# Sliding-window attention probabilities turned by VectorE and a DRAM scratch instead of TensorE

## The chip, the cores and the metric

The kernel runs on one core of a Trainium2 chip. Its time is the device time of one execution in microseconds (us). Before the change it is 2295.64 us, the median of 3 runs (2295.2 to 2296.63). The engines are PE (TensorE, matmuls), DVE (VectorE), ACT (ScalarE), POOL (GpSimd) and SP (SyncE, which here issues every DMA).

## The reference

Two blocks of two layers each work on x of 256 x 1024 in float32. Block 1 (retention, chunk attention, differential attention, gated merge, feed-forward network) isn't touched by the change. Each layer of block 2 is feed-forward, a mixing stage, feed-forward, and a gated embedding. The change lies in the mixing stage, whose second branch is sliding-window attention with 16 query heads of width 64 over 4 key/value heads:

```python
u = rmsnorm(h, mix_norm); z = u @ w_in            # convolved q/k, v, gates, i/f, a_q, a_k, a_v, g_m, g_a
hm = head_rmsnorm(mlstm_chunkwise(mq, mk, mv, ig, lf), ...) * sigmoid(m_o)
aq = head_rmsnorm(a_q.reshape(b, t, 16, 64), a_q_norm); ak = head_rmsnorm(a_k..., a_k_norm)
# swa_gqa_sinks, queries in 2 blocks of 128, causal window of 128:
scores = where(valid, (q @ k.T) * 64**-0.5, -inf)
mx = maximum(max(scores), sink); pr = exp(scores - mx)
den = sum(pr) + exp(sink - mx);  ha = (pr / den) @ v
merged = sigmoid(g_m) * (hm @ w_branch_m) + sigmoid(g_a) * (ha @ w_branch_a)
h = h + merged @ w_out
```

## The kernel before, in words

**Weights.** All weights come as a stream of units of 128 x 1024 floats. SP loads unit u + 13 into one of 13 `raw` buffers once PE has done unit u (L1177). ACT copies a unit rounded to fp32r into `wh` (step `hi`, L1372, 10 buffers), DVE subtracts to `wl` (step `lo`, L1602), and PE multiplies three times (high x high, low x high, high x low: L2113, L2117, L2118, or L2100 to L2102 for chunks in feature form). A unit of 512 columns is 12 matmuls, one in feature form is 24 matmuls of 256 columns. Results gather in four PSUM banks, in two pairs; a chunk may start once the pair's last chunk has been taken out of it (semaphores `d_done`). Two more banks (`TB`) take transposes and every second head's scores, one (`SB`) scores, one (`OB`) attention outputs.

**Order.** A planner (`plan_net`) writes one list of steps, and each engine walks it in order and issues its own part of each step. In the mixing stage of block 2 (`plan_block2`) a list of dense steps (56 weight units, with the conv, gate and merge steps that take out their banks) is woven with a list of side steps (the attention and the recurrent branch). `weave` reads a string of digits: the i-th says how many weight units go between two side steps. A side step's place, in what follows, is the number of units ahead of it. `place_splits` then sets each unit's `hi` ten units ahead of PE and its `lo` nine. Units 0 to 3 are the chunks conv 0 and conv 1, 4 to 7 a value chunk, 8 to 11 conv 2 and 3, 12 to 15 a value chunk, 16 to 19 conv 4 and 5, 20 to 23 a gate, 24 to 27 conv 6 and 7, 28 to 31 a gate, 32 to 39 gates of the attention branch, 40 to 47 its output product.

**A conv chunk** is taken out by ACT (a tap into `mT`, L1485) and by DVE (six multiply-adds, L1892), and only then are its banks free.

**The attention of block 2.** Heads go in pairs. `aa_s` makes the scores of two heads on PE (L2234, L2237: one head on the upper, one on the lower half of the rows), DVE adds the mask and takes the maximum (L1989, L1991) and works out the bias (L1998 to L2002), ACT takes the exponentials with their sums in place in `Pn` (L1558), all under one step. `even` works out the reciprocal of the sum on DVE (L1742, L1744), and ACT scales the probabilities in place (L1384, four instructions). `probs_T`, once for each head, is three PE transposes of `Pn` (L2160) into a `TB` bank and an ACT copy to `PT` (L1447). `aa_pv` multiplies with the values (L2249, L2251), and `o_split` splits four heads' output. The function `heads` lays these steps out; block 1 uses it too. The places of `aa_s` are 6, 8, 12, 16, 19, 23, 27 and 32, those of `aa_pv` 12, 16, 19, 23, 27, 32, 37 and 38, and the 16 `probs_T` of a layer lie at 10, 11, 14, 15, 17, 18, 20, 21, 24, 25, 31, 31, 34, 35, 37, 37. The `aa_pv` of one pair stands beside the `aa_s` of another in six places; `m_rows` (38) starts the recurrent branch.

**The scratch.** Some operands (q, k and others) are transposed without PE: DVE transposes 32 x 32 blocks (step `block`, L1628), SP writes them out with four DMAs (`out`, L1190), waits for them and reads them back in another order (`back`, L1194), and ACT copies them to where PE reads them (`copy`, L1393). The query half `aq1` is blocked right after its chunk, ahead of the woven stretch, its `out` goes ahead of it too, and its `back` is at place 3. At place 1 stand `m_log` and `a_sum` (sums of squares, L1923), the second of which ends with the reciprocal root on DVE (L1583 to L1594, 13 small instructions, each waiting for the one before).

## Time and profile before

| | before |
|---|---|
| median of the runs | 2295.64 us |
| profiled execution, its own time | 2293.15 us |
| its span | 2291.4 us |
| PE busy | 2278.3 us (99%) |
| DVE busy | 1533.0 us (67%) |
| ACT busy | 1232.8 us (54%) |
| POOL busy | 134.6 us (6%) |
| granted TensorE clock | 1.0 |

A row of the page or of a timeline names the engine, the line of the kernel, the output and inputs, and its time. Matmul records overlap, since matmuls are pipelined: the time that one costs is the distance between two starts, not its length. The span is the time between first and last instruction of the profiled execution. Idle time of an engine stands in brackets with what ended it; "issue" means that the profile shows no releaser.

### The profile page before, as it was taken

How to read it: one execution, taken by the hardware profiler on the slowest of the kernel's cores; microseconds unless marked ns; L12 is line 12 of the kernel's file. 1: busy time of each engine (PE TensorE's matmuls, PEld its weight loads, DVE VectorE, ACT ScalarE, POOL GpSimd, SP SyncE). 2: the span in 40 equal slices, each digit the busy share in tenths (PEclk: the TensorE clock that was granted, in tenths of full speed). 3: DMA queues.
4: the chain of work that ended last, by engine and by line, in shares of the span. 5: the costliest groups of instructions: out<-in, count | busy, mean ns of one | idle time of the engine just before them, and what ended most of it. 6: DMA issues, size and time to landing. Idle time of an engine off the chain costs nothing.

```text
span 2291.4 us, 30120 instructions
## 1 busy us (share of the span) xinstructions
PE 2278.3 (99%) x11144; PEld 1902.6 (83%) x11144; DVE 1533.0 (67%) x2411; ACT 1232.8 (54%) x1890; POOL 134.6 (6%) x141
## 2 busy tenths in 40 slices
PE   9999999999999999999999999999999999999999
PEld 8887888888888888888888888888888888888887
DVE  6667786566687866676487666664765687657654
ACT  6556444445555444355467754554544477645443
POOL 3140000013220000000000000000000000000000
PEclk9999999999999999999999999999999999999999
DMA  8556568756485587487564444875677564456772
GB/s 337 197 181 257 192 230 293 225 184 211 148 293 192 184 278 240 164 274 248 188 232 154 165 153 160 270 244 195 220 239 239 180 221 157 148 175 204 233 238 87
DMA packets 179857, 483.08 MB, mean 211 GB/s; under 512 B 20480, under 2 KB 65152, under 8 KB 178688
## 3 DMA queue, kind: packets, MB, share of 16 engines
q1 hardware_dynamic: 179712, 481.16, 62.8%
q8 instruction: 90, 1.47, 0.3%
q14 instruction: 55, 0.45, 0.1%
HBM read 452.24 MB, written 28.84 MB: 210 GB/s over the span
## 4 chain that ended last, share of the span: by engine, by line
PE 94%; DVE 3%; DMA 1%; ACT 1%; issue 1%; SPq 0%; DVEq 0%; ACTq 0%
PE bank L2113 28%; PE bank L2118 27%; PE bank L2117 27%; PE bank L2160 2%; PE bank L2100 2%; PE bank L2101 2%; PE bank L2102 2%; DMA raw<-in_weights 1%; DVE wl L1602 1%; PE bank L2249 1%; PE bank L2211 0%; PE bank L2182 0%; PE bank L2234 0%; ACT wh L1372 0%; SPq L1190 0%
## 5 line engine op out<-in xcount | busy, mean ns | idle before, releaser
L1372 ACT ACTIVATE wh<-raw 128x1024 fp32r<-128x1024 f32 (+1 forms) x778 | 813.6, 1051 | 774.7 <-PE bank L2118 684.1
L1602 DVE TENSOR_TENSOR wl<-raw,wh 128x1024 fp32r<-128x1024 f32 (+1 forms) x778 | 932.7, 1229 | 271.0 <-ACT wh L1372 267.8
L2113 PE MATMUL bank<-wh,xh 128*128 128x512 f32 (+1 forms) x2102 | 825.8, 393 | 5.3 <-issue 4.0
L2118 PE MATMUL bank<-wh,xl 128*128 128x512 f32 (+1 forms) x2102 | 815.9, 388 | 0.0
L2117 PE MATMUL bank<-wl,xh 128*128 128x512 f32 (+1 forms) x2102 | 814.9, 388 | 0.0
L2113 PEld LDWEIGHTS bank<-wh,xh 128*128 128x128 f32 x2102 | 394.7, 188 | 86.9 <-issue 7.8
L2118 PEld LDWEIGHTS bank<-wh,xl 128*128 128x128 f32 x2102 | 394.5, 188 | 81.1
L2117 PEld LDWEIGHTS bank<-wl,xh 128*128 128x128 f32 x2102 | 394.9, 188 | 77.1
L2113 PE MATMUL bank<-wh,act_h 128*128 128x512 f32 x528 | 205.9, 390 | 0.0
L2118 PE MATMUL bank<-wh,act_l 128*128 128x512 f32 x512 | 199.3, 389 | 0.0
L2117 PE MATMUL bank<-wl,act_h 128*128 128x512 f32 x512 | 199.3, 389 | 0.0
L2113 PEld LDWEIGHTS bank<-wh,act_h 128*128 128x128 f32 x528 | 99.1, 188 | 20.4
L2118 PEld LDWEIGHTS bank<-wh,act_l 128*128 128x128 f32 x512 | 96.1, 188 | 20.1
L2117 PEld LDWEIGHTS bank<-wl,act_h 128*128 128x128 f32 x512 | 96.1, 188 | 19.6
L2100 PE MATMUL bank<-xh,wh 128*128 128x256 f32 x384 | 110.6, 288 | 0.0
L2102 PE MATMUL bank<-xh,wl 128*128 128x256 f32 x384 | 108.6, 283 | 0.0
L2101 PE MATMUL bank<-xl,wh 128*128 128x256 f32 x384 | 108.6, 283 | 0.0
L2039 DVE SCALAR_TENSOR_TENSOR ffn_a<-bank,scr,ffn_s 128x256 f32<-128x256 f32 (+1 forms) x96 | 39.6, 457 | 72.3 <-ACT ffn_s L1568 72.2
L1405 ACT ACTIVATE act_h<-ffn_a 128x512 fp32r<-128x512 f32 x66 | 41.6, 630 | 70.8 <-DMA ffn_a<-turn 70.4
L2100 PEld LDWEIGHTS bank<-xh,wh 128*128 128x128 f32 x384 | 73.5, 191 | 1.4 <-issue 1.0
L2101 PEld LDWEIGHTS bank<-xl,wh 128*128 128x128 f32 x384 | 73.6, 192 | 0.1
L2102 PEld LDWEIGHTS bank<-xh,wl 128*128 128x128 f32 x384 | 73.5, 191 | 0.0
(347 smaller groups left out, 2068.5 us busy)
## 6 DMA issues: line engine op xcount, KB each, us to landing
raw<-in_weights SPq DMA_DIRECT2D x760, 512.0 KB, 4.3
turn<-ffn_s SPq DMA_DIRECT2D x264, 64.0 KB, 2.8
ffn_a<-turn SPq DMA_DIRECT2D x66, 256.0 KB, 4.6
raw<-in_weights SPq DMA_DIRECT2D x16, 384.0 KB, 3.4
ln<-in_ln SPq DMA_DIRECT2D x4, 1024.0 KB, 7.5
moved<-merged SPq DMA_DIRECT2D x32, 128.0 KB, 6.6
merged<-moved SPq DMA_DIRECT2D x8, 512.0 KB, 5.3
bias<-in_bias SPq DMA_DIRECT2D x2, 1024.0 KB, 8.6
```

Of the source, the lines that this page charges most:

```text
L1372: act.activation(wh[:, u % NH, 0:used(u)], raw[:, u % NR, 0:used(u)], ACT.Copy).then_inc(hi_done, 1)
L1405: act.activation(b["act_h"][:, 2 * st.i:2 * st.i + 2, :].rearrange("p k (r b n) -> p (k r) b n", r=R, b=4), act_in(st.i), ACT.Copy).then_i ...
L1602: dve.tensor_tensor(wl[:, u % NR, 0:used(u)], raw[:, u % NR, 0:used(u)], wh[:, u % NH, 0:used(u)].bitcast(F32), ALU.subtract).then_inc(lo_ ...
L2039: ins = dve.scalar_tensor_tensor(dst, up, root[:, r:r + 1], s_in, ALU.mult, ALU.mult)
L2100: pe.matmul(out, w_h, lh[:, kt, :], start=st.first and i == 0, stop=False)
L2101: pe.matmul(out, w_h, ll[:, kt, :], start=False, stop=False)
L2102: last = pe.matmul(out, w_l, lh[:, kt, :], start=False, stop=st.last and i == st.nk - 1)
L2113: pe.matmul(out, h, w_h, start=st.first and i == 0, stop=False)
L2117: pe.matmul(out, h, w_l, start=False, stop=False)
L2118: last = pe.matmul(out, lo, w_h, start=False, stop=ends)
L2160: last = pe.transpose(bank[:, i * P:(i + 1) * P], piece, ident[:, :])
L2249: pe.matmul(out, vs[:, 0, :], pt[:, 0:S], start=True, stop=False)
```

## The change

1. `weave` takes for each side step its place (units ahead of it) instead of digits. Side steps are sorted by place, so they can overtake each other. The places of block 1 are the running sums of its old digits.
2. In block 2 each pair of heads runs through seven steps, at offsets from a start place: scores (+0), exponentials (+1), scaling (+3), `block` (+4), `out` (+5), `back` (+7), product (+10). The eight pairs start at places 6, 9, 12, 15, 19, 22, 25 and 28, and `PLACES_2` puts every step where these numbers say; the last two products lie at 35 and 38.
3. The exponentials are a step of their own, `aa_exp`. The scaling goes from ACT to POOL, as two instructions for the pair (2 x 256 and 2 x 128 columns).
4. `probs_T` of the attention goes: no PE transposes, no ACT copy to `PT`. In its place DVE transposes 32 x 32 blocks of 768 columns into one of three buffers (two parts of `merged`, and `PT`), SP writes it out with four DMAs of 96 KB and reads it back with one of 384 KB, and PE reads the result in place, its moving operand in runs of 32 floats.
5. In `Pn` and in the score banks the 128-column part (first query tile) now lies ahead of the 256-column part.
6. The reciprocal root becomes the step `a_root` at place 2, behind conv 0. `aq1` goes through `block`, `out`, `back` and `copy` at 7, 8, 9 and 15, staged in `mo`. `m_spread` (POOL) goes from 6 to 14, `m_rows` from 38 to 35, the load of `gain_ffn2` from behind the second gate to behind unit 39.

```diff
-UNITS_AMONG_2 = "100110300011211002110001101011110011110401001111100100111101101000101020040102"
+PLACES_2 = (1, 1, 1, 2, 2, 3, 7, 8, 9, 15, 6, 14, 6, 7, 9, 9, 10, 10, 11, 12, 12, 13, 13, 13, 14, 15, 15, 16, 16, 16,
+            16, 17, 18, 19, 19, 19, 19, 19, 20, 20, 22, 22, 22, 22, 23, 23, 24, 25, 25, 25, 25, 26, 26, 26, 27, 28,
+            28, 29, 29, 29, 29, 30, 31, 32, 32, 32, 32, 33, 35, 35, 38, 38, 35, 39, 40, 41, 42, 42, 43, 44, 44, 45,
...
+PAIRS_AT = (6, 9, 12, 15, 19, 22, 25, 28)
+PAIR_STEPS = (("pv", 10), ("back", 7), ("exp", 1), ("even", 3), ("s", 0), ("block", 4), ("out", 5))
...
-    def weave(self, before, dense, side, table):
+    def weave(self, before, dense, side, places):
+        assert len(places) == len(side), (len(places), len(side))
         self.steps = before
+        left = sorted(zip(places, side), key=lambda pair: pair[0])
+        done = 0
+        for st in dense:
+            if st.kind == "unit":
+                while left and left[0][0] <= done:
+                    self.steps.append(left.pop(0)[1])
...
+                done += 1
+            self.steps.append(st)
+        self.steps += [sd for _, sd in left]
...
-            p.moved("block", name, kept=q[name])
+                p.moved("block", "aq0", kept=q["aq0"])
...
-    p.moved("out", "aq1")
...
-    for name in ("ak", "aq0", "aq1"):
-        if name == "aq1":
-            p.moved("back", name)
-        c_a = p.moved("copy", name)
+    p.add("a_root")
+    for name in ("ak", "aq0"):
+        p.moved("copy", name)
+    for what in ("block", "out", "back", "copy"):
+        c_a = p.moved(what, "aq1", kept=q["aq1"], m=p.cc["copied"] - 1)
...
-    q["o"] = heads(p, "aa", AH // 2, scores, q["akv"])
+    for _, _, what, pair in sorted((at + after, k, what, pair) for pair, at in enumerate(PAIRS_AT)
+                                   for k, (what, after) in enumerate(PAIR_STEPS)):
+        h = 2 * pair
+        if what == "s":
+            done[h], maxed[h] = scores(h)[1], p.cc["maxed"]
+        elif what == "exp":
+            p.add("aa_exp", h=h, mx=maxed[h])
+        elif what == "even":
+            evens[pair] = p.count("even", 2)
+            p.add("even", h=h, of="aa", soft=done[h], m=p.count("shares"))
+        elif what == "block":
+            p.moved("block", f"pair{pair}", h=h, m=evens[pair])
+        elif what in ("out", "back"):
+            p.moved(what, f"pair{pair}", h=h)
+        else:
...
+            p.add("aa_pv", h=h, o=q["o"], name=f"pair{pair}", kept=q["akv"])
...
+        for i in range(AH // 2):
+            stage[f"pair{i}"] = (flat[:, 0:768], flat[:, 768:1536], b["PT"][:, :, :].rearrange("p a n -> p (a n)"))[i % 3]
...
+                    elif st.kind == "even" and st.of == "aa":
+                        n = st.h
+                        pool.wait_ge(shares, st.m)
+                        for r in (1, 0):
+                            part = b["Pn"][:, n % 4:n % 4 + 2, 128:384] if r else b["Pn"][:, n % 4:n % 4 + 2, 0:128]
+                            last = pool.tensor_tensor(part, part, of2(rc, n)[:, 2 * r:2 * r + 2].unsqueeze(2)
+                                                      .broadcast_to([P, 2, 256 if r else P]), ALU.mult)
+                        last.then_inc(evened, 2)
...
-                    elif k == "even" and st.of == "aa":
-                        act.wait_ge(shares, st.m)
-                        for i in range(2):
-                            for r in (1, 0):
...
-                                last = act.activation(part, part, ACT.Copy, scale=rc[:, at:at + 1])
-                            last.then_inc(evened, 1)
...
-                    elif k == "aa_s":
+                    elif k == "aa_exp":
...
+                    elif k == "block" and st.name.startswith("pair"):
+                        dve.wait_ge(evened, st.m)
+                        dve.transpose(stage[st.name].rearrange("p (q m n) -> p q m n", q=4, m=6),
+                                      b["Pn"][:, st.h % 4:st.h % 4 + 2, :].rearrange("p a n -> p (a n)")
+                                      .rearrange("p (m q n) -> p q m n", m=6, q=4)).then_inc(blocked, 1)
...
                     elif k in ("ca_pv", "aa_pv"):
-                        turned(st.t)
+                        if k == "ca_pv":
+                            turned(st.t)
+                        else:
+                            pe.wait_ge(moved_back[st.name], 16 * (st.l + 1))
...
+                        if k == "aa_pv":
+                            pairs = landed[st.name].rearrange("p (b m n) -> p m b n", b=4, m=6)
+                            sides = [(out, pairs[:, 3 * i:3 * i + 3], vs) for i, (out, pt, vs) in enumerate(sides)]
```

## Rows read from the trace of the kernel before

**Rows 1.** The page, the chain that ended last, by engine.

```profile
PE 94%; DVE 3%; DMA 1%; ACT 1%; issue 1%; SPq 0%; DVEq 0%; ACTq 0%
```

**Rows 2.** Waits of PE: total us, times, longest.

```profile
PE bank L2113 <- issue: 4.0, 2, 2.0
```

**Rows 3.** Timeline 1177 to 1192: start us, length, engine, line, operation, count, idle before.

```profile
1177.51 1.30 DVE L1628 STREAM_TRANSPOSE merged<-aqk 128x512 f32<-128x512 f32 x2 [0.24 <-ACT aqk L1410]
...
1184.83 0.18 DVE L1583 TENSOR_SCALAR scr<-sc 128x32 f32<-128x32 f32 x1
...
1187.51 0.18 DVE L1594 TENSOR_SCALAR sc<-scr 128x32 f32<-128x32 f32 x1
...
1188.87 2.94 DVE L1892 SCALAR_TENSOR_TENSOR mT<-bank,convw,mT 128x255 f32<-128x255 f32 x6
...
1186.44 1.00 ACT L1485 ACTIVATE mT<-bank,convw 128x256 f32<-128x256 f32 x2
...
1191.91 0.47 PE L2113 MATMUL bank<-wh,xh 128*128 128x512 f32 x1 [1.97 <-issue]
```

**Rows 4.** Timeline of PE around three transposes.

```profile
1224.28 0.40 PE L2118 MATMUL bank<-wh,xl 128*128 128x512 f32 x1
1224.52 0.49 PE L2160 MATMUL bank<-ident,Pn 128*128 128x128 f32 x3
...
1225.08 0.39 PE L2117 MATMUL bank<-wl,xh 128*128 128x512 f32 x1
```

**Rows 5.** Timeline of PE: scores alone, then scores with products.

```profile
1197.23 0.39 PE L2118 MATMUL bank<-wh,xl 128*128 128x512 f32 x1
1197.55 0.70 PE L2234 MATMUL bank<-akT,aqT 64*128 64x256 f32 x4
...
1198.74 0.40 PE L2117 MATMUL bank<-wl,xh 128*128 128x512 f32 x1
...
1217.08 0.28 PE L2102 MATMUL bank<-xh,wl 128*128 128x256 f32 x1
1217.29 0.70 PE L2234 MATMUL bank<-akT,aqT 64*128 64x256 f32 x4
...
1219.28 0.40 PE L2117 MATMUL bank<-wl,xh 128*128 128x512 f32 x1
```

**Rows 6.** Windows, layer 1: PE, PEld, DVE, ACT, POOL busy (x), clock, DMA share, GB/s.

```profile
1178.00:1310.00 132.00, 130.03 (x847) 112.15 (x846) 100.26 (x234) 101.98 (x208) 2.08 (x6) 1.00 0.54 183
```

**Rows 7.** Timeline of DVE behind the first scores.

```profile
1204.90 0.16 DVE L1742 TENSOR_TENSOR scr<-sc 128x4 f32<-128x4 f32 x1 [1.26 <-ACT sc L1561]
...
1212.31 1.23 DVE L1602 TENSOR_TENSOR wl<-raw,wh 128x1024 fp32r<-128x1024 f32 x1 [2.33 <-ACT wh L1372]
...
1223.28 0.39 DVE L1989 CUSTOM_DVE_ANT_0 Pn<-bank,masks 128x256 f32<-128x256 f32 x1
```

**Rows 8.** POOL timeline; then by line: count, ns min/median/max, first and last start.

```profile
1201.04 1.04 POOL L1352 TENSOR_TENSOR pick<-ident 128x512 fp32r<-128x512 f32 x1
...
L1998 DVE TENSOR_TENSOR sc<-sc x16: 163/164/1018, 1201.1 to 1953.5; 128x4 f32<-128x4 f32 x16
...
L1336 POOL TENSOR_TENSOR rs<-rq,rope x4: 735/1720/1805, 38.7 to 521.0; 128x256 f32<-128x256 f32 x4
...
L1384 ACT ACTIVATE Pn<-Pn,scr x64: 386/447/512, 1205.7 to 1965.0; 128x256 f32<-128x256 f32 x32, 128x128 f32<-128x128 f32 x32
```

**Rows 9.** Line L1190 (ns); then DMA issues: count, KB each, median us to landing.

```profile
L1190 SPq DMA_DIRECT2D moved<-merged x32: 430/442/2212, 169.5 to 1845.4; - x32
...
raw<-in_weights SPq DMA_DIRECT2D x760, 512.0 KB, 4.3
...
moved<-merged SPq DMA_DIRECT2D x32, 128.0 KB, 6.6
merged<-moved SPq DMA_DIRECT2D x8, 512.0 KB, 5.3
...
moved<-cv SPq DMA_DIRECT2D x8, 128.0 KB, 3.0
```

More of the change, by code:

```diff
@@ L169, in begin @@
         return kept
-    def weave(self, before, dense, side, table):
-        dense = list(dense)
-        def take(n):
-            while dense and (n > 0 or dense[0].kind != "unit"):
-                st = dense.pop(0)
-                if st.kind == "unit":
-                    assert not any(sd.t is not None and sd.t == st.after_t for sd in left), st.u
-                    assert not any(sd.kind == "o_split" and sd.o + 1 == st.after_o for sd in left), st.u
-                    n -= 1
-                self.steps.append(st)
-        assert len(table) == len(side) + 1, (len(table), len(side))
-        self.steps = before
-        left = list(side)
-        take(int(table[0]))
-        for sd, n in zip(side, table[1:]):
-            left.pop(0)
-            self.steps.append(sd)
-            take(int(n))
-        take(len(dense))
+    def weave(self, before, dense, side, places):
+        assert len(places) == len(side), (len(places), len(side))
+        self.steps = before
+        left = sorted(zip(places, side), key=lambda pair: pair[0])
[4 more added lines that the diff above has]
+                    self.steps.append(left.pop(0)[1])
+                assert not any(sd.t is not None and sd.t == st.after_t for _, sd in left), st.u
+                assert not any(sd.kind == "o_split" and sd.o + 1 == st.after_o for _, sd in left), st.u
+                done += 1
+            self.steps.append(st)
+        self.steps += [sd for _, sd in left]
     def flip(self):
@@ L474, in plan_block1 @@
         merge(1, j, "w_branch_b", "ob", 4, j, ob_o + 1)
-    p.weave(before, dense_a + p.begin(), side, UNITS_AMONG_1)
+    p.weave(before, dense_a + p.begin(), side, PLACES_1)
     kept = p.begin()
@@ L711, in plan_block2 @@
     silu(7)
-    p.add("load", name="gain_ffn2", n=p.cc["mgated"])
     def gate2(of, c0, j, free):
@@ L719, in plan_block2 @@
     g_a = [gate2("ha", 6664, j, None) for j in range(2)]
+    p.add("load", name="gain_ffn2", n=p.cc["mgated"])
     dense_a = p.begin()
@@ L760, in plan_block2 @@
     g_m = [gate2("hm", 5640, j, c_a[j]) for j in range(2)]
-    p.weave(before, dense_a + p.begin(), side, UNITS_AMONG_2)
+    p.weave(before, dense_a + p.begin(), side, PLACES_2)
     kept = p.begin()
@@ L1187, in _ @@
                         sp.wait_ge(blocked, st.n)
-                        to = a["moved"][MOVED.index(st.name)].rearrange("(q j b n) -> b j q n", q=4, j=32, b=4)
+                        part = stage[st.name]
+                        to = a["moved"][MOVED.index(st.name), 0:P * part.shape[1]].rearrange("(q j b n) -> b j q n", q=4, j=32, b=4)
                         for k in range(4):
-                            sp.dma_start(to[k], stage[st.name][32 * k:32 * k + 32, :].rearrange("p (q n) -> p q n", q=4))\
+                            sp.dma_start(to[k], part[32 * k:32 * k + 32, :].rearrange("p (q n) -> p q n", q=4))\
                               .then_inc(moved_out[st.name], 16)
@@ L1193, in _ @@
                         sp.wait_ge(moved_out[st.name], 64 * (st.l + 1))
-                        sp.dma_start(landed[st.name], a["moved"][MOVED.index(st.name)].rearrange("(p n) -> p n", p=P))\
+                        part = landed[st.name]
+                        sp.dma_start(part, a["moved"][MOVED.index(st.name), 0:P * part.shape[1]].rearrange("(p n) -> p n", p=P))\
                           .then_inc(moved_back[st.name], 16)
@@ L1555, in _ @@
                             for r in (1, 0):
[L1556 removed]
+                                part = b["Pn"][:, n % 4, 128:384] if r else b["Pn"][:, n % 4, 0:128]
                                 at = 16 * r + n
@@ L1615, in _ @@
                         elif st.kept:
+                            if st.name == "aq1":
+                                dve.wait_ge(copied, st.m)
                             for r in range(R):
```

40 lines of the change are left out of this document (24 added, 16 removed), and 1 row of the table PLACES_2.

## Prediction

> **What bounds the kernel.** I read the page's chain first: TensorE (PE) is 94% of it [rows 1]. So an edit counts if it removes PE time, or if it opens or closes a gap on PE. Then the waits of PE: of a few microseconds in all, 4.0 us are two gaps of 2.0 us ahead of L2113, put down to "issue" [rows 2]. The timeline of the stretch shows the first of them: PE stands still 1.97 us until 1191.91, right after the first two conv chunks of a layer of the second block [rows 3]; the other lies at the same place of the other layer. What ends it is VectorE (DVE). Its six conv multiply-adds (L1892), which free the banks for the next chunk, ran from 1188.87 to 1191.81 although ScalarE's taps for them stood from 1186.44 on [rows 3]. DVE was late with the block transposes of aq1 (1.30 us at 1177.51) and with the root chain (1184.83 to 1187.69, 13 dependent instructions of 0.2 us) [rows 3]. Block 1 is not touched: the running sums of its old string of digits are the new places one by one. All that follows is for one layer of block 2, times two.
>
> **PE instructions removed.** A pair of heads had two groups of three transposes (L2160). In the timeline three 128x512 matmuls around such a group start at 1224.28, 1224.52 (the transposes) and 1225.08 after one more matmul; without it two pitches of 0.23 would have passed, so a group costs 0.80 - 0.46 = 0.34 us [rows 4]. 16 groups: -5.4 us.
>
> **PE instructions moved.** Work in another format between the weight matmuls costs a little at its edges. From the matmul before a score group that stands alone to the second one behind it 1.51 us pass (1197.23 to 1198.74), less two pitches 0.46 = 1.05 us; its leading edge shows as 0.32 instead of 0.23 (1197.23 to 1197.55), and with as much at its trailing edge standing alone costs 0.2 us [rows 5]. Scores and products standing together take 2.20 - 0.12 - 0.23 = 1.85 us [rows 5]. Before, the order has 10 such places per layer (s; s; six of s+pv; pv; pv+rows) and after has 13 (s at 6, 9, 12, 15, 28; pv at 16, 29, 32, 38; pv+s at 19, 22, 25; pv+rows at 35): 3 x 0.2 = +0.6 us. The products now read their moving operand in runs of 32 floats. No row shows such a read; lower bound 0 (no row speaks for a gain), upper bound that the products double: a pv is 1.85 - 1.05 = 0.8 us, times 8 = 6.4. I take 0, since the products have as many columns as before and a run spans 32 of them. Net of the PE program: -5.4 + 0.6 = -4.8 us.
>
> **The gap after the first conv.** The root chain becomes a step of its own (a_root) at place 2, behind conv 0, and aq1's transposes go to place 7. Without the 1.30 and 2.9 us DVE is free before ScalarE's taps, whose first ends near 1186.95; then 2.94 us of conv end at 1189.9, when PE is just done with its fourth feature unit (1191.91 - 1.97 = 1189.94). What is late next is ScalarE's tap, by about 0.1 us. So -1.9 us. Bounds: -2.0 (all of it) and 0 (if ScalarE's queue moves later by as much; it keeps the same steps there, which is why I take the far end).
>
> **What is added to DVE.** Per pair one block transpose of 768 columns: 1.30 for two of 512 gives 0.65 x 1.5 = 1.0 us [rows 3], 8.0 us a layer. The 2.9 and 1.3 us moved behind conv 0 come on top, locally. DVE is busy 100.3 of the 132 us of the stretch [rows 6], so 108 of some 126: it fits in the sum, but DVE now trails PE more at places 2 to 19. It trails already: scores that PE made at 1217.29 are reduced by DVE at 1223.28 [rows 5, 7].
>
> **What is added to GpSimd (POOL).** Scaling goes from ScalarE (32 instructions of 0.447 us a layer, 14.3 us, on an engine that PE does not wait for there) [rows 8] to POOL, two instructions a pair of 512 and 256 columns. A POOL tensor_tensor of 512 took 1.04 us [rows 8], one of 256 0.74 at best and 1.80 at worst [rows 8]; so 1.8 to 3.6 us a pair (the larger one doubled too), on an engine busy 2 us in the whole stretch [rows 6]. One place (2.7 to 2.9 us) lies between the step "even" and the transposes that wait for it, so it is hidden. But it delays DVE too: while POOL ran 1.04 us from 1201.04, a DVE instruction of four columns (L1998) that takes 0.164 took 1.018 [rows 8]. I take 1 us a pair on DVE, bounds 0 and 1.8 (both POOL instructions met in full).
> The Trainium skill has this as a rule (SBUF — State Buffer, "Who interferes with whom"): a VectorE instruction with two SBUF inputs and a GpSimd one that reads SBUF exclude each other for the whole instruction. This is the rule that speaks against the change; the trace agrees, 1.018 us beside 1.04. By it the weight subtractions (L1602) are held and the score reductions, which read one input from PSUM, are not; a price of 0 on DVE would need that the two never meet.
>
> **The new chain of a pair.** Behind "block" come four "out" DMAs on SyncE (SP), one "back", and then PE's pv waits. SP also issues the weight loads, so each wait of SP delays those. A weight load is 13 units ahead and its split ten ahead of PE, so 3 units (8.2 us) less 4.3 us landing [rows 9] are free before even the split is late, and PE itself only some 9 units later: a wait of up to 6 us costs nothing. The 64 "out" and 16 "back" DMAs of both layers bring 0.8 MB a pair on DMA engines busy 54% [rows 6].
> Durations: four issues 2.0 us (0.44 each and up), out landing 3.0 us (cv) to 6.6 us (merged, median), back 5.3 us plus 0.4 issue [rows 9]: 10.7 to 14.3 us from the end of DVE's transpose to PE. From "block" (p+4) to "pv" (p+10) there are 6 units of 2.73 (12 x 0.2275) or 2.88 us (24 x 0.12) and some score groups, about 19 us. So DVE may trail by 5 to 8 us. The tightest is pair 1. PE reaches place 12 at 1217.29 - 1.9 - 2 x 0.33 = 1214.7. DVE gets to those scores near 1223.2: relative to 1223.28 it has +1.0 (end of the root chain 1192.8 instead of conv 0 at 1191.8), +1.3 (aq1), +1.0 (pair 0), +1 (POOL), and gets back 4.4 us of waits for ScalarE (four from 1.26 at 1204.90 over 2.33 at 1212.31 to 0.28 at 1213.82) [rows 7], whose exponentials no longer stand in the scores' own step and whose scaling is gone. Then 2.1 (scores) + 1.2 (a split) + 1.0 (block) = 1227.5. Plus 10.7 is 1238.2 with the short landing, 1241.8 with the long. PE gets to that pv (place 19) at 1214.7 + 1.05 + 4 x 2.73 + 1.05 + 1.0 + 3 x 2.88 = 1237.4. So PE waits 0.8 us, or 4.4. I take +1.0 us a layer (near the short one: DMA here is half idle, and cv's outs went through a like stretch), bounds 0 and 4.4. Later pairs lie among row chunks with less DVE work, and any wait of PE lets DVE catch up, so the 4.4 does not add up pair by pair.
> Edits at 0: aq1's own trip (block 7, out 8, back 9, copy 15) makes SP wait up to 6 us between out and back, covered as above, and its first reader is the scores at place 19; m_spread, 2 us of POOL [rows 6], has from place 14 to m_rows at 35; m_rows itself goes from beside one pv to beside another; the load of gain_ffn2 goes behind the gates, and its reader is the end of the stage; ScalarE's PT copies go without anyone having waited.
>
> **Sum.** Per layer -4.8 - 1.9 + 1.0 = -5.7; two layers -11.4 us. Against the profiled execution (2293.15, span 2291.4): 2281.8. The median of the runs, 2295.64, is 2.5 higher than the profiled one; on it I forecast 2284.2.
>
> **Rivals.**
> A. The long way decides: DVE trails more or outs land as merged's did, PE waits 2.5 to 4.4 us a layer for the scratch. For: merged's 6.6 us, and pair 0 and 1 write in merged; against: those rows were taken beside loads of 1 MB. -4.8 - 1.9 + 3.5 = -3.2 a layer, 2289.3.
> B. The change does not reach the gap: the tap stays late, PE still stands 2 us. Then -4.8 + 1.0 = -3.8 a layer, 2288.0. For: ScalarE was busy throughout there; against: taps at 1186.44 were 2.4 us before DVE took them [rows 3].
> C. Slower: DVE becomes the bound of places 2 to 32 through POOL. If each POOL instruction is stretched as 0.74 was to 1.80 and holds DVE for it, a pair costs 1.0 + 3.6 = 4.6 us of DVE, 37 a layer: 100.3 + 37 = 137 us in a stretch that PE leaves in 125. PE would then end with DVE, 137 - 132 = +5 us a layer, 2305. It decides from about 4.0 us a pair ((132 - 100.3) / 8). Against: only two-input instructions were seen held, and POOL's stretched ones were waiting, not holding. The doubled products of the moved operand (+6.4 a layer against -5.7) would give 2297 and belong on this side too.
>
> **Chances.** Forecast (-8.5 to -13.4 us, 2282.2 to 2287.1) 0.60; A 0.14, B 0.10; no difference, as a mixture of A and B with more, 0.07; C and doubled products 0.09. A measurement of this kernel can tell 0.2%, 4.6 us. A and B at -6 to -8 are beyond it; part of A is not. Faster 0.80, same 0.11, slower 0.09. The range takes in all gains and no losses at one end (-4.8 - 2.0 a layer, 2282) and A at the other, so 2281.5 to 2291.
>
> **What would show it.** PE's L2160 on Pn falls from 192 to 96; the gap ahead of L2113 shrinks from 2.0 to about 0.1; DVE's first L1892 starts near 1187 on the old clock of the stretch; L1628-like transposes of 768 columns take 1.0; POOL's scaling 1.8 to 2.8 a pair; PE's waits name a DMA (pairs) for about 1 us a layer. It is wrong if PE's waits on the scratch or on DVE exceed 3 us a layer, if pv is longer than 0.8 us, or if score groups cost more than 1.05.

## The result, and the profile after

| | before | after | after, again |
|---|---|---|---|
| median of the runs | 2295.42 us (4 runs) | 2280.81 us (4) | 2281.04 us (6) |
| lowest to highest | 2294.44 to 2296.63 | 2280.09 to 2283.18 | 2279.0 to 2284.07 |
| profiled execution | 2293.15 | 2283.18 | 2280.9 |

The change makes the kernel faster by 14.6 us: ratio 0.9937, 95% interval 0.9924 to 0.9949; the second time 0.994 (0.9927 to 0.9954). The forecast was 2284.2 with a range from 2281.5 to 2291: the direction is right, the time lies 3.4 us below the forecast and 0.7 us outside the range.

The page after, the chain that ended last, by engine (answers to [rows 1]):

```profile
PE 96%; DVE 2%; DMA 1%; ACT 1%; issue 0%; POOL 0%; DVEq 0%; ACTq 0%
```

The waits of PE over the whole span (total us, times, longest), as [rows 2]:

```profile
PE bank L2217 <- ACT kT L1421: 2.5, 1, 2.5
PE bank L2088 <- DVE gt L1602: 1.5, 1, 1.5
PE bank L2148 <- DVE xl L1703: 0.6, 1, 0.6
PE bank L2148 <- issue: 0.5, 2, 0.2
```

L2148 is the old L2113: the two gaps went from 4.0 to 0.5 us. No line names the scratch or the pairs. The longest wait (for kT, a transposed operand of block 1, 2.5 us) lies in block 1, which the change doesn't touch; in the profile before it was 1.1. Behind it the granted clock of this execution falls (0.57 in the window 194 to 196), and wait and clock together make it 3.0 us later there than the profile before.

The stretch behind the first conv, DVE, ACT and PE (answers to [rows 3]; this execution is 2.8 us later there, because of block 1):

```profile
1189.90 2.94 DVE L1927 SCALAR_TENSOR_TENSOR mT<-bank,convw,mT 128x255 f32<-128x255 f32 x6 [1.69 <-PE bank L2137]
1192.76 0.17 DVE L1611 TENSOR_SCALAR scr<-sc 128x32 f32<-128x32 f32 x1
...
1195.44 0.18 DVE L1622 TENSOR_SCALAR sc<-scr 128x32 f32<-128x32 f32 x1
...
1189.21 1.00 ACT L1513 ACTIVATE mT<-bank,convw 128x256 f32<-128x256 f32 x2
...
1192.95 0.47 PE L2148 MATMUL bank<-wh,xh 128*128 128x512 f32 x1 [0.22 <-issue]
```

DVE now stands idle 1.69 us ahead of the conv instead of being late for it, and the root chain follows behind it.

The window of layer 1 (columns as in [rows 6]):

```profile
1178.00:1310.00 132.00, 131.78 (x840) 112.56 (x838) 114.58 (x251) 89.01 (x166) 18.06 (x22) 1.00 0.74 232
```

DVE 14.3 us more, ACT 13.0 less, POOL 16.0 more, DMA share 0.74 instead of 0.54. The changed kernel is faster, so the same window holds more of its work. From the first to the last weight matmul of the same units (1186.06 to 1310.03 before, 1188.84 to 1306.33 after) DVE is busy 92.5 us of 124.0 before and 102.4 of 117.5 after: 9.9 us more, where the forecast had 8.0 for the block transposes and 1 us a pair behind POOL, 16 in all.

By line: PE's transposes of the probabilities, the products of both branches, DVE's block transposes, the bias instruction (the old L1998) and POOL's scaling (ns min/median/max, first and last start):

```profile
L2195 PE MATMUL bank<-ident,Pn x96: 270/272/331, 83.8 to 1995.9; 128*128 128x128 f32 x96
...
L2292 PE MATMUL bank<-merged,av x48: 379/404/431, 1230.7 to 1961.0; 128*64 128x256 f32 x48
...
L2292 PE MATMUL bank<-PT,cv x32: 379/404/430, 90.9 to 594.1; 128*64 128x256 f32 x32
...
L1634 DVE STREAM_TRANSPOSE merged<-Pn x12: 960/972/973, 1217.2 to 1945.6; 128x768 f32<-128x768 f32 x12
...
L2033 DVE TENSOR_TENSOR sc<-sc x16: 163/523/525, 1205.0 to 1935.1; 128x4 f32<-128x4 f32 x16
...
L1376 POOL TENSOR_TENSOR Pn<-Pn,scr x32: 609/1042/1933, 1210.5 to 1942.9; 128x512 f32<-128x512 f32 x16, 128x256 f32<-128x256 f32 x16
```

The products with their moving operand in runs of 32 floats (merged,av) take 404 ns, as do those of block 1 that read PT in one run. Lengths of matmuls overlap, so the distance of starts decides: from the first product of a pair to what follows the last, 0.80 us pass before and 0.80 after. The read pattern costs nothing. POOL's work shows on one DVE instruction a pair, 0.52 us instead of 0.16 in six of the eight pairs of each layer.

The trip of pair 1 through the scratch, which the forecast took for the tightest, in the timeline: DVE's block transpose, SP's `out` and `back`, PE's product:

```profile
1227.31 0.97 DVE L1634 STREAM_TRANSPOSE merged<-Pn 128x768 f32<-128x768 f32 x1
...
1228.31 3.02 SPq L1217 DMA_DIRECT2D moved<-merged  x4
...
1232.84 0.33 SPq L1222 DMA_DIRECT2D merged<-moved  x1
...
1240.35 0.65 PE L2292 MATMUL bank<-merged,av 128*64 128x256 f32 x4
```

The page's DMA issues of the pairs in `merged`: count, KB each, median us to landing (answers to [rows 9]):

```profile
moved<-merged SPq DMA_DIRECT2D x48, 96.0 KB, 2.1
merged<-moved SPq DMA_DIRECT2D x12, 384.0 KB, 5.2
```

From the end of the transpose (1228.28) to `back`'s issue 4.6 us pass. With the median landing of 5.2 us the data stand at 1238.1; this `back` by itself landed in 4.9 us, at 1237.7. PE comes at 1240.35, so 2.6 us are to spare (2.2 by the median). Read in the same way, each pair by its own landing, the slack of the 16 pairs runs from 2.2 (pair 5) to 5.7 us in this profile and from 1.7 (pair 6) to 5.3 in the second one. Pairs 0, 1, 5 and 6 are tight, not pair 1 alone.

**Where the time went.** Both kernels do the same 9920 weight matmuls in the same order, so the start of each can be set against its twin. The difference after minus before is +2.8 us at the entry of block 2 (block 1's own variation), -3.7 behind its first layer and -10.0 behind the second: 6.5 and 6.3 us gained in block 2. In finer steps the first layer gives 1.75 at the gap and 4.8 over the pairs. The second profile of the changed kernel gives 6.5 and 6.2, with block 1 within 0.5 us of before. So block 2 is worth -12.7 to -12.8 us against a forecast of -11.4, and profiled execution to profiled execution the change is worth 12.25 us (2293.15 to 2280.9), not 14.6. Two things were to be found: why the wait for the scratch stayed away, and where 2.4 us between profiles and medians come from.

### The profile page after: what moved, and what is told of

Its sections match the earlier page's. It is cut to its first block, busy times and chain, and to the rows that moved or that the text cites. A ratio compares the mean times of both kernels' runs of the same rounds, so it can differ in the third digit from the quotient of the medians.

```text
span 2281.5 us, 29920 instructions
## 1 busy us (share of the span) xinstructions
PE 2270.4 (100%) x11048; PEld 1894.6 (83%) x11048; DVE 1549.5 (68%) x2427; ACT 1199.1 (53%) x1794; POOL 166.8 (7%) x173
## 4 chain that ended last, share of the span: by engine, by line
PE 96%; DVE 2%; DMA 1%; ACT 1%; issue 0%; POOL 0%; DVEq 0%; ACTq 0%
PE bank L2148 28%; PE bank L2153 28%; PE bank L2152 28%; PE bank L2135 2%; PE bank L2136 2%; PE bank L2137 2%; PE bank L2195 2%; DMA raw<-in_weights 1%; DVE wl L1630 1%; PE bank L2292 1%; PE bank L2246 0%; PE bank L2217 0%; PE bank L2269 0%; ACT wh L1408 0%; PE bank L2294 0%; PE bank L2113 0%
## 5 line engine op out<-in xcount | busy, mean ns | idle before, releaser
L2148 PE MATMUL bank<-wh,xh 128*128 128x512 f32 (+1 forms) x2102 | 825.2, 393 | 1.6 <-DVE xl L1703 0.6
L2148 PEld LDWEIGHTS bank<-wh,xh 128*128 128x128 f32 x2102 | 394.6, 188 | 84.7 <-issue 4.1
L2148 PE MATMUL bank<-wh,act_h 128*128 128x512 f32 x528 | 205.9, 390 | 0.0
L2148 PEld LDWEIGHTS bank<-wh,act_h 128*128 128x128 f32 x528 | 99.1, 188 | 20.3
L1335 POOL TENSOR_TENSOR scr<-scr 128x1 f32<-128x1 f32 x12 | 10.2, 852 | 978.3 <-DVE scr L1862 640.5
```

The source lines that it names most:

```text
L2148: pe.matmul(out, h, w_h, start=st.first and i == 0, stop=False)
```

## The experiments

Names with r derive from the changed kernel, names with b from the one before. "In the trace" means the difference of the starts of the same weight matmuls, over block 2 alone where not said otherwise. The kernel before, run beside them, had medians of 2295.7 us (r1 to r4), 2296.1 (b1, b2, r5, r6) and 2294.0 (b3, r7 to r9), so that medians of different groups can be apart by a microsecond or two for other reasons than the edit. A "dip" is a stretch in which the granted TensorE clock falls from 1.00 to 0.50 (2.4 to 1.2 GHz) and comes back.

**1. r1_after_again: the changed kernel, unchanged.**

> The changed kernel once more, unchanged. The time forecast was 2284.2, measured were 2280.81 (profiled execution 2283.18). Theory: the forecast's sum per layer is right but for the +1.0 us wait for the scratch, which is 0 (-6.7 a layer, so -13.4 us), and the 2.5 us between the profiled execution before and its median doesn't belong to the kernel: it lies in untouched block 1, where one execution gains or loses some 2 us at a gap of PE behind a late DMA or at a lower granted clock. Expected: 13 to 14.6 us under the kernel before, 2280.5 to 2282, and a profile in which block 2 takes what it took in the first profile (within 0.5 us) while block 1 may differ by 1 to 3 us. Rival: the 1.3 us more than the traces' 13.1 are gained in block 2 in the runs without a profile; then block 2 would differ between two profiles of the same kernel.

Measured 2281.04 us. The two profiles of this kernel agree in block 2 within 0.1 us a layer and differ by 2.3 us in block 1, where the first has its wait of 2.5 us for kT and the dip behind it. The first part of the expectation holds; that the 2.5 us between profile and median lie in block 1 alone does not (experiment 8).

**2. r2_root_early: the root chain back ahead of conv 0.**

```diff
-PLACES_2 = (1, 1, 1, 2, 2, 3, 7, ...
+PLACES_2 = (1, 1, 1, 1, 2, 3, 7, ...
```

> The root chain back at place 1, ahead of conv 0, all else as changed. Theory: VectorE then begins conv 0 later by the chain (13 instructions, 2.9 us, started near 1186 instead of 1192.8), at about 1189.9 + 0.7, and PE stands 0.7 to 0.8 us a layer ahead of its fifth unit: +1.5 us, 2282.3. Rival 1: the root alone made the old gap: +3.5 us, 2284.3. Rival 2: the slack behind conv 0 covers it: 0, 2280.8. The gap's own row (idle time ahead of the first matmul of unit 4) tells them apart.

Measured 2284.95 us (2282.17 to 2285.82). The waits of PE:

```profile
PE bank L2145 <- issue: 3.0, 2, 1.5
```

The gaps are 1.5 us each instead of 0.25, and the trace shows +1.27 and +0.98 us in the two layers. By this row the truth lies between theory (0.7 to 0.8) and rival 1: the root made 1.25 us of a gap of 1.97, and 0.25 stay in the changed kernel too; the other 0.5 us went with the rest of the change, of which aq1's transposes are the part that lay ahead. The median rose by 3.9, to where rival 1 had put it, and more than the 2.3 of the trace. Three of the five executions had a mean granted clock of 0.999, none of them profiled: whether gaps of 1.5 us draw dips too is open.

**3. r3_aq1_early and r5_aq1_early2: aq1's transposes and trip back ahead of the stretch, the root kept behind conv 0.** r3 also made all pairs wait for aq1's copy.

```diff
-                p.moved("block", "aq0", kept=q["aq0"])
+            p.moved("block", name, kept=q[name])
...
     p.moved("back", "aq0")
+    p.moved("out", "aq1")
...
-    for name in ("ak", "aq0"):
-        p.moved("copy", name)
-    for what in ("block", "out", "back", "copy"):
-        c_a = p.moved(what, "aq1", kept=q["aq1"], m=p.cc["copied"] - 1)
+    for name in ("ak", "aq0", "aq1"):
+        if name == "aq1":
+            p.moved("back", name)
+        c_a = p.moved("copy", name)
...
+# r3 alone: the scores of every pair wait for that copy
-after_c=c_a - (i < AH // 2)
+after_c=c_a
```

> The block transposes of aq1 (1.30 us of VectorE) and its trip back where they were, ahead of the woven stretch, the root chain kept behind conv 0. Theory: they lie before VectorE has to wait for ScalarE's taps anyhow; the gap stays closed and the later pairs come 1.3 us earlier on VectorE, which nobody waits for: 0 us, 2280.8 (within 0.5). Rival: with 1.3 us more ahead of conv 0 VectorE is late by 0.3 to 1.3 us a layer: +0.6 to +2.6 us. Together with the run that moves the root alone it says whether the old gap needed both.

> As r3_aq1_early, but with the scores of the first four pairs waiting only for the first query half, as in both given kernels (r3 made all pairs wait for aq1, and PE stood 2.25 us a layer for that copy). Theory: the gap behind conv 0 stays closed without aq1's move too, nothing waits for aq1: 2280.8 (within 0.5). Rival: 1.3 us of VectorE ahead of conv 0 open the gap again: +0.6 to +2.6 us.

r5 measured 2281.47 us (2280.72 to 2284.33), the gap 0.25 us a layer, the first layer in the trace +0.0, the second +0.9, all of it ahead of the mixing stage. The theory holds: with the root behind conv 0, aq1's move is worth nothing for PE at the gap. r3 was a miss of the edit and measured 2287.77 (2285.28 to 2290.88), but it shows what a wait of PE costs. Its waits:

```profile
PE bank L2265 <- ACT aqT L1419: 4.5, 2, 2.2
```

The windows around the first wait (columns as in [rows 6]):

```profile
1194.00:1198.00 4.00, 1.75 (x10) 1.17 (x8) 3.86 (x8) 2.80 (x3) 0.00 (x0) 0.96 0.66 218
1198.00:1200.00 2.00, 2.00 (x9) 1.65 (x10) 2.00 (x3) 0.00 (x0) 0.00 (x0) 0.50 0.18 74
1200.00:1202.00 2.00, 2.00 (x8) 1.54 (x7) 1.92 (x10) 0.00 (x0) 0.00 (x0) 0.72 0.00 0
1202.00:1204.00 2.00, 2.00 (x10) 1.65 (x9) 1.63 (x4) 0.63 (x1) 0.00 (x0) 1.00 0.00 0
```

PE stood 2.25 us, and behind it the granted clock was 0.50, that is 1.2 GHz instead of 2.4, before it came back. The trace loses 3.8 us in this layer and 3.9 in the mixing stage of the other: about 1.6 us more than the wait itself.

**4. r4_group: two score groups moved to where products stand.**

```diff
+PAIR_OVER = {(3, 's'): 16, (3, 'exp'): 17, (7, 's'): 29, (7, 'exp'): 30}
...
-    for _, _, what, pair in sorted((at + after, k, what, pair) ...
+    for _, _, what, pair in sorted((PAIR_OVER.get((pair, what), at + after), k, what, pair) ...
```

> The scores of the fourth and the eighth pair (with their exponentials) one place later, 16 and 29 instead of 15 and 28, where products stand: 11 instead of 13 lone groups of another format between the weight matmuls of a layer. Theory: a lone group's edges cost 0.2 us, so 2 x 2 x 0.2 = -0.8 us, 2280.0, and no wait of PE for the scratch appears although VectorE gets those scores 2.8 us later (slack 3 to 5 us at these pairs). Rival 1: edges cost nothing: 0. Rival 2: the later scores eat the slack and PE waits at the products of pair 3 or 7: +0.5 to +3 us.

Measured 2280.68 us (2279.67 to 2285.06), not to be told from 2281.04. The trace, which is finer, shows -0.45 and -0.34 us: -0.8 in all, as forecast, and no wait for the scratch. The price of 0.2 us for a lone group (one that stands alone between weight matmuls) holds. It is the best version tried, by the trace alone.

**5. b1_root_late: the kernel before with the root chain behind conv 0, nothing else.**

```diff
-UNITS_AMONG_2 = "100110300...
+UNITS_AMONG_2 = "1001010300...
...
+    p.add("a_root")
...
-                        if r == R - 1:
-                            dve.wait_ge(summed, R * (st.l + 1))
+                    elif k == "a_root":
+                        dve.wait_ge(summed, R * (st.l + 1))
```

> The kernel before with one part of the change alone: the root chain as a step of its own behind conv 0; aq1, the probabilities and the exponentials as before. Theory: this alone closes both gaps of 1.97 us, so against the profiled execution before (2293.15) its profile shows -3.5 to -4 us, about 2289.3, and since the dips of the granted clock that other executions of the kernel before have (0.999 or 0.998 over the whole span in 9 of 13, at 2295.4 to 2299.7) follow the gaps, its median goes further, to about 2289.5: -6 us against the median before. Rival 1: the median moves by the gaps alone, -4: 2291.7; then the dips have another source. Rival 2: without aq1 out of VectorE's way the gap only shrinks (by 1 us a layer): 2293.5.

Measured 2296.04 us (2294.08 to 2300.66, 11 runs), ratio 1.0002 (0.9993 to 1.0011): nothing gained, and outside all that the expectation had named (2289.5, 2291.7, 2293.5). The waits of PE:

```profile
PE bank L2161 <- ACT Pn L1385: 2.8, 2, 1.4
PE bank L2101 <- ACT mv L1411: 1.6, 2, 0.8
...
PE bank L2114 <- issue: 0.5, 2, 0.2
```

The gap is closed (0.5), as forecast, and PE stands instead 0.82 us for ACT's value copies and 1.41 us for ACT's scaling, 20 and 35 us later. The steps of the trace in the first layer are -1.74, +1.07, +1.71 (those of the second are alike), so each layer loses 1.0 us. The timeline of ACT shows why:

```profile
1203.59 0.60 ACT L1559 ACTIVATE Pn<-Pn,sc 128x256 f32<-128x256 f32 x1 [5.71 <-DVE sc L2003]
...
1209.11 1.05 ACT L1411 ACTIVATE mv<-bank 128x512 f32<-128x512 f32 x2
...
1224.46 1.49 ACT L1385 ACTIVATE Pn<-Pn,scr 128x256 f32<-128x256 f32 x4 [4.68 <-DVE scr L1745]
```

ACT's exponentials stood in the step of the scores and waited 5.71 us for DVE, and they and the scaling (1.48 us) lay ahead of the value copies in the queue; PE's transposes waited for a scaling that waited 4.68 us for DVE. My reading: while PE stood 2 us after conv 0, DVE had that much time to catch up, and closing the gap pays only together with the parts of the change that take ACT out of PE's way: exponentials as a step of their own, scaling on POOL, no transposes of Pn on PE. No run adds these parts one by one to b1. r8 below shows that the scaling alone is not the main one: back on ACT it costs 0.5 us a layer. I had put -1.9 a layer on the root's move as if it stood alone.

**6. r6_pv8 and r7_pv9: less time for the trip through the scratch.**

```diff
-PAIR_STEPS = (("pv", 10), ...
+PAIR_STEPS = (("pv", 8), ...      # r7: 9
```

> The changed kernel with each product eight places behind its scores instead of ten (some 5.6 us less for the trip through the scratch). The slack between the landing of back and the product was 2.2 us at the tightest pair (1) and 2.9 to 5 at the others. Theory: PE waits for the scratch at pair 1 by 3 us or so and at others by up to 2.5, each wait letting VectorE catch up, so 3 to 4 us a layer and, if a wait is over 2.2 us, some 1.5 to 2 us more through the clock: +6 to +12 us, 2287 to 2293. Rival: the trip is shorter as soon as less lies beside it: under +2 us; then the forecast's durations of the trip were too long by the whole 5 us, and the scratch was never near.

> Each product nine places behind its scores instead of ten. With eight places PE waited for the scratch 14 times, 1.9 us each, 26 us in all, and lost 34 us with what the clock took. Theory: the trip has a slack of its own at every pair (2.2 us at pair 1, about 3 to 4 at others) and no pair makes it up for the next, so one place less (2.7 to 2.9 us) leaves waits of 0.5 to 1 us at one to three pairs of a layer: 1 to 4 us in all, none long enough for the clock: 2282 to 2285. Rival: waits add as with eight places: over 10 us.

r6 measured 2315.95 us (2313.93 to 2317.36), far beyond both expectations; r7 2284.95 (2283.99 to 2287.31), in the median at the top of its theory's range, with more waiting in its profile than the theory's 1 to 4 us. The waits of PE in r6, then in r7:

```profile
PE bank L2289 <- DMA merged<-moved: 22.2, 10, 4.0
PE bank L2289 <- DMA PT<-moved: 4.1, 4, 1.6
```

```profile
PE bank L2289 <- DMA merged<-moved: 5.6, 5, 2.5
```

With eight places 14 of 16 pairs wait, 1.9 us each, 26.3 us in all. The forecast's sentence that such waits don't add pair by pair is wrong: a wait moves everything behind it alike, also the scores of the next pair, so each pair pays for its own trip. An estimate bears this out: two places are some 5.6 us, and what each pair lacks of them by its own slack in the first profile of the changed kernel adds up to 30 us over the 16 pairs. With nine places 5 pairs wait, 1.1 us each (the longest 2.5, without a dip); with ten, none. In the trace r6 loses 16.3 and 19.9 us in the two layers, dips behind five of its waits included, and r7 4.7 and 1.9. Both kernels have fewer places where scores and products stand together (none with eight, two with nine a layer, instead of three), so some tenths of a microsecond a layer are edges.

**7. r8_scale_act and r9_pool_more: POOL's part taken away, and made larger** (the lines shown are r9's).

```diff
                         pool.wait_ge(shares, st.m)
+                        for _ in range(3):
+                            link(pool.tensor_tensor(b["junk"][:, :], b["Pn"][:, n % 4, 128:384],
+                                                    b["Pn"][:, n % 4 + 1, 128:384], ALU.mult))
```

r8 puts the four scaling instructions on ACT, in the same place of the order, and leaves POOL without them.

> The changed kernel with the scaling back on ScalarE (four instructions of 0.45 us a pair) in the same place of the order, GpSimd idle there. Theory: time the same within 0.5 us, 2281; the small VectorE instruction of the bias (L2033, 0.52 us beside GpSimd) goes back to 0.16 us, which shows the whole price of GpSimd's scaling on VectorE as 0.4 us a pair. Rival 1: ScalarE is late for PE (it waits for wh or taps): +1 to +4 us. Rival 2: GpSimd's lock did cost PE something: faster by 1 us or more.

> Three more linked multiplies of 256 columns with both inputs in the SBUF on GpSimd, ahead of the scaling of each pair (results unused). The slower rival of the forecast was that GpSimd stretches itself and holds VectorE. Theory: the extra 0.6 to 0.8 us each make the scaling end 2 to 2.5 us later; a block transpose of VectorE waits for it 0 to 1.5 us, and VectorE's two-input instructions beside it take up to 1 us longer; the trip's slack (2.2 us at pair 1) takes most of it: PE waits 0 to 2 us a layer, 2281 to 2285. Rival: GpSimd's instructions are stretched to 1.8 us beside VectorE and hold it: over 4 us a pair, and then the whole stretch is VectorE's: over +20 us.

r8 measured 2283.81 us (2280.2 to 2286.23), 2.8 above r1 where the theory had 0.5. The trace of the mixing stages shows +0.5 us a layer; the other 3.7 us by which its profile is longer than r1's lie ahead of the two mixing stages (2.5 and 1.2 us), in steps that r8 did not change. The bias instruction on DVE in layer 1:

```profile
L2033 DVE TENSOR_TENSOR sc<-sc x8: 164/165/165, 1205.2 to 1281.3; 128x4 f32<-128x4 f32 x8
```

0.165 us for all eight, against 0.523 for six of eight with the scaling on POOL: so GpSimd does hold VectorE, 0.36 us at such a meeting, and PE does not wait for it. Over the same units all of DVE is busy 98.9 us in r8 and 102.3 in r1: 3.4 us a layer, 0.4 us a pair, is the whole price of POOL's scaling on DVE. The Trainium skill states in "SBUF — State Buffer", section "Who interferes with whom", that a VectorE instruction with two SBUF inputs and a GpSimd one that reads SBUF exclude each other; the trace agrees in kind, and in size it is under half of the 1 us a pair that I took. Scaling on ACT makes PE wait a little (0.5 us ahead of a unit of each layer), so the move to POOL is worth about 1 us of trace.

r9 measured 2293.52 us (2291.27 to 2297.13), between its theory (to 2285) and its rival (over 2301). PE, DVE and POOL in the timeline where it shows, then PE at the same place of the second layer:

```profile
1274.04 0.76 PE L2151 MATMUL bank<-wh,xh 128*128 128x512 f32 x1 [3.30 <-issue]
...
1262.17 0.98 DVE L1637 STREAM_TRANSPOSE merged<-Pn 128x768 f32<-128x768 f32 x1 [1.51 <-POOL Pn L1379]
...
1271.01 2.93 DVE L1930 SCALAR_TENSOR_TENSOR mT<-bank,convw,mT 128x255 f32<-128x255 f32 x6
...
1267.56 2.37 POOL L1375 TENSOR_TENSOR junk<-Pn 128x256 f32<-128x256 f32 x3 [5.42 <-DVE scr L1782]
1270.01 2.54 POOL L1379 TENSOR_TENSOR Pn<-Pn,scr 128x512 f32<-128x512 f32 x2
...
1936.72 0.47 PE L2151 MATMUL bank<-wh,xh 128*128 128x512 f32 x1 [3.29 <-issue]
```

The windows behind the gap of the first layer, and one behind that of the second:

```profile
1274.00:1276.00 2.00, 1.96 (x5) 1.61 (x6) 2.00 (x3) 1.63 (x4) 0.00 (x0) 0.50 0.00 0
1276.00:1278.00 2.00, 2.00 (x6) 1.53 (x5) 2.00 (x3) 0.00 (x0) 0.00 (x0) 0.50 0.75 174
...
1936.00:1938.00 2.00, 1.28 (x6) 1.09 (x7) 1.96 (x4) 2.00 (x4) 0.00 (x0) 1.00 0.00 0
```

POOL's 4.9 us a pair (1.7 in the changed kernel) make DVE wait up to 1.5 us for the scaling at six of the eight pairs of layer 1, 7.5 us in all, and hold its two-input instructions (DVE is busy 106.5 us over the layer's units instead of 102.3). DVE reaches the fourth conv pair late, and PE stands 3.3 us for its banks. In the first layer the clock takes 2.5 us more, and the trace loses 6.4 us; in the second, behind a gap of the same length, the clock stays at 1.00, and it loses 4.8. It is not the scratch that gives way (one wait of 0.7 us) but the banks, through DVE. The theory had the wrong place.

**8. b3_one_transpose, and the kernel before profiled four more times (b2, b4, b5, b6).**

```diff
                             src = [pn[:, 256:384], pn[:, 0:128], pn[:, 128:256]]
+                            if st.of == "aa":
+                                src = src[:1]
```

> The kernel before with one transpose of the probabilities on PE for each head instead of three (the other two thirds are left out, so that part of PT is not what it should be), ScalarE's copies as before. Measures the price of a group by itself: theory, three transposes cost 0.34 us of which 0.107 each are pitch and nearly nothing is the edge, so 32 groups (16 a layer) x 2 x 0.107 = -6.8 us in the trace. Rival: the edges (change of format) are most of the 0.34: -2 us or less.

b3 measured 2289.49 us (2287.14 to 2293.91), 4.5 under the 2294.03 of the kernel before beside it. In the trace the first layer is -3.1 us, in steps of 0.4 to 0.45 for each two groups, that is 0.1 us for each transpose; the second -3.5 but for a loss of 1.5 us behind its gap. That is near the forecast of -3.4 a layer: three transposes cost 0.34 us with little at the edges, so 16 groups are 5.4.

> The kernel before once more, unchanged, with a second profile. If this execution comes out at 2295 or more, theory: its excess over 2293.15 is seen as a stretch of granted clock 0.5 to 0.7 right behind one of the gaps ahead of the fifth unit of block 2's mixing stage, or behind a gap in block 1. Rival: it is spread over the whole run, or lies in DMA waits. If it comes out at 2291.5 to 2293.5, nothing but the length of the gaps is learnt from it.

> The kernel before, unchanged, a third profile. Theory: where the granted clock over the span is 0.999 or 0.998, the trace has a stretch of granted clock 0.5 to 0.7 of about 2 us right behind one of the 2.0 us gaps ahead of the fifth unit of the mixing stage (1.5 to 2.3 us lost each), as b3_one_transpose had in its second layer. Rival: every such stretch lies in block 1, behind the wait for kT, which both kernels share; then the 2.5 us are not the change's.

b5 and b6 had the same expectation as b4. The profiled executions took 2295.09 (b2), 2295.22 (b4), 2295.01 (b5) and 2292.99 us (b6). PE of b5 at the gap of the first layer, in the timeline and in the window behind:

```profile
1192.04 0.47 PE L2113 MATMUL bank<-wh,xh 128*128 128x512 f32 x1 [1.96 <-issue]
...
1193.14 0.63 PE L2117 MATMUL bank<-wl,xh 128*128 128x512 f32 x1
1193.57 0.63 PE L2118 MATMUL bank<-wh,xl 128*128 128x512 f32 x1
```

```profile
1194.00:1196.00 2.00, 2.00 (x6) 1.63 (x5) 1.93 (x5) 0.21 (x1) 0.00 (x0) 0.50 0.01 4
```

PE of b6 at the same place, timeline and window:

```profile
1191.62 0.47 PE L2113 MATMUL bank<-wh,xh 128*128 128x512 f32 x1 [1.96 <-issue]
...
1192.62 0.40 PE L2117 MATMUL bank<-wl,xh 128*128 128x512 f32 x1
1192.85 0.39 PE L2118 MATMUL bank<-wh,xl 128*128 128x512 f32 x1
```

```profile
1194.00:1196.00 2.00, 2.00 (x10) 1.68 (x9) 1.89 (x5) 1.06 (x1) 0.00 (x0) 1.00 0.25 43
```

The same gap of 1.96 us; in b5 the clock falls to 0.50 behind it and matmuls start 0.43 us apart instead of 0.23, which costs 1.6 us; in b6 it does not fall. b4 has such a dip behind the gap of the second layer (1.6 us), b3 too (1.5). b2 has its dip in block 1, behind a wait of 2.0 us for kT, which both kernels share. So the rival, all dips in block 1, is refuted, and the theory holds for two of three: in the six profiles of kernels with the two gaps (before, b2 to b6), 3 of the 12 gaps were followed by a dip. A gap of 2.0 us is a lottery, and a lost draw costs nearly as much again. Longer gaps are one too: those of 2.2 us in r3 and the first of 3.3 us in r9 drew a dip, the 2.5 us of r7 and the second 3.3 us of r9 did not.

The runs say how often the clock fell, though not where. Of 80 executions of the kernel before, 28 had a mean granted clock of 1.000 (median 2292.99 us), 43 of 0.999 (2295.26) and 9 of 0.998 (2298.55). Of 10 of the changed kernel 8 had 1.000 (2280.88) and 2 had 0.999 (2283.62); b1, with its gaps split into waits of 1.4 us and less, had 2 of 11 below 1.000. b1 also shows the two effects apart: its nine executions at 1.000 have a median of 2295.7, 2.7 above the kernel before at the same clock, so it won the dips and lost as much to its new waits. At clock 1.000 the change is worth 2292.99 - 2280.88 = 12.1 us, near what the traces show (12.25). That the rest of the 14.6 are dips which no longer occur is what the counts say, 52 of 80 against 2 of 10. How many of the 52 lay behind the two gaps and how many in block 1 is not shown: only four of these executions were profiled, and one of the three dips in them lay in block 1.

## Why the prediction was right or wrong

- **The bound.** PE's chain and the two gaps were the right thing to read; nothing else of weight moved.
- **PE instructions.** -5.4 for the transposes and +0.6 for three more lone groups, a layer: the trace gives -4.8 over the pairs, and b3 and r4 confirm each term by itself. The products at 0 more: confirmed (0.80 us from first start to what follows, before and after).
- **The gap.** -1.9 forecast, -1.75 measured in the first layer and -1.8 in the second. The next late thing was to be ACT's tap; the profile puts DVE's 1.69 us of waiting down to PE's own bank, and ACT's first tap ends only 0.2 us before DVE starts. The reason was incomplete: the root alone makes 1.25 us of it (r2), moving aq1's transposes is not needed once the root is gone (r5), and b1 shows that in the kernel before all of it, and 1.0 us more, comes back as other waits. I named "what is late next" at the gap itself, not 20 and 35 us down the line.
- **The wait for the scratch, the first step that failed.** "I take +1.0 us a layer": measured 0, the lower bound. Pair 1 was forecast to be 0.8 us late and had 2.6 to spare. Of these 3.4 us, 2.2 lie in how far DVE trails PE (10.6 us from PE's arrival at place 12 to the end of the block transpose, forecast 12.8) and 1.3 in the trip (9.4 us, forecast 10.7: `out` took 4.6 us from transpose to `back`, `back` 4.9). POOL's hold on DVE, 0.4 us a pair, was under half of what I took. PE's own way from there, 22.7 us, was exact. Yet the step was near the edge: r7 shows waits with one place less. My claim that waits would not add up is refuted by r6. With 2.8 us less for the trip (r7) the loss was 2 to 5 us a layer, with 5.6 us less (r6) 16 to 20, several times the 4.4 of the upper bound.
- **The offset of 2.5 us, the second step that failed, and the one that put the result outside the range.** "The median of the runs, 2295.64, is 2.5 higher than the profiled one; on it I forecast 2284.2": I carried that difference over to the changed kernel. It did not belong to the changed kernel: the profile before was an execution without a dip, and 52 of 80 others had a mean clock below 1.000. In the changed kernel the profile without a dip (2280.9) and the median (2281.04) agree, and the one with a dip (2283.18) stands 2.4 above. Where all the dips of the kernel before lay is open, as said above. The two parts are of like size: without the wait the forecast would have been 2282.2, still inside the range, whose lower end took in a wait of 0; without the offset too 2279.7; 2280.8 was measured. The other gains came out 0.7 us smaller than forecast (12.7 us in the trace against 13.4 without the wait), which by luck hid a part of the miss.
- **Rivals.** A and B did not occur. C was put at 4.0 us of DVE a pair. r9, with POOL at 4.9 us a pair, shows its end (DVE late for its banks) but only part of its mechanism: DVE is held for 7.6 us in layer 1 (106.5 us busy, 98.9 in r8) and waits another 7.5 us for POOL's results, which C did not have. Against the changed kernel it costs 6.4 and 4.8 us a layer; C had put 10.7 (5 above the kernel before).

## What to carry to other kernels

Ask of every gap what it hides: closing it by one move (b1) handed its 2 us, and 1 us more, to the next two waits, and the gain came only in the kernel that has those out of the way too. Price a gap of TensorE not by its length alone: behind some gaps of 1.96 to 3.3 us here the clock halved and cost 1.5 to 2.5 us more, behind others not, and a single profile may show none of it, so compare the granted clock of all executions before a median is set against a profile. And where a chain runs beside the bound engine with a fixed lead, count its slack pair by pair: waits repeat for each pair, they don't absorb one another.

## What the hardware did that I had not expected

Gaps of PE of the same length, 1.96 us, at the same instruction were followed by a granted clock of 0.50 in one execution and 1.00 in another, and so were the two gaps of 3.3 us of r9 in one and the same execution; gaps of 1.7 us and less were not followed by such a fall in any profile here (r2's executions without a profile leave it open for 1.5 us). A block transpose of 128 x 768 on DVE takes 0.97 us, and an `out` of 96 KB lands in 2.1 us where [rows 9] had 6.6 for 128 KB; the 128 KB writes of the changed kernel's own page take 8.9, and no run here tells how much of that is size and how much what lies beside them. POOL's scaling of 512 columns takes 1.93 us in layer 1 where it starts beside a split of weights on DVE (two inputs from SBUF) and 1.04 beside the score reductions, which read a PSUM bank; it holds the bias instruction of DVE for only 0.36 us.
